# RMSNorm inside a two-layer trunk kernel: the second token half's inverse root is formed on all 128 partitions

### What is the reference?

```python
def modulated(j, y):
    return _rmsnorm(y, g[j]) * (1 + mod[:, :, 3 * j + 1]) + mod[:, :, 3 * j]
# _rmsnorm(y, g) = y / sqrt(mean(y * y) + 1e-6) * g, for each token

x = x + 0.5 * mod[:, :, 2] * _swiglu(modulated(0, x), ffn_w_in[l, 0], ffn_w_out[l, 0])
h = modulated(1, x)
...
x = x + mod[:, :, 5] * out
x = x + 0.5 * mod[:, :, 8] * _swiglu(modulated(2, x), ffn_w_in[l, 1], ffn_w_out[l, 1])
```

### What does the change do?

For the second half of norms 1 to 5, one fp32 product of a 128 x 128 matrix of ones with the 320 columns of `ss` puts every token's sum on all partitions. ScalarE takes the root of these 128 x 320 sums and writes it over `ss`, and VectorE takes the reciprocal in place in two parts of 160 columns, the first after the scaling of tiles 6 and 7 of the first half, the second after the low part of tile 5. The three column sums, the three spreading products and ScalarE's copy of the second half are gone. The first half is as before.

```diff
             def first_double(f, n):
 
                 plain_parts(f, 0, range(2), range(2))
-                half_sums(n, 1)
-                plain_parts(f, 0, range(2, HK), range(2))
-                spread_inverse(n, 1)
-                plain_parts(f, 0, range(HK, KT), range(2))
+                wide_sums(n, 1)
+                plain_parts(f, 0, range(2, KT), range(2))
                 plain_parts(f, 1, range(KT), range(2))
...
-            def half_sums(n, hf):
+            def wide_sums(n, hf):
 
                 pe.wait_ge(square_added, half_squares(n, hf))
+                pe.matmul(spread_of[hf], ones[:, :], ss[:, half_of(hf)], start=True, stop=True).then_inc(sums_ready, 1)
...
+            def wide_root(n, hf):
 
                 act.wait_ge(sums_ready, TT + norms_before(n, hf) + 1)
-                act.activation(rms[:, hf, :], token_sums[hf], ACT.Sqrt, scale=1.0 / D, bias=eps[:, 0:1])\
+                act.activation(ss[:, half_of(hf)], spread_of[hf], ACT.Sqrt, scale=1.0 / D, bias=eps[:, 0:1])\
                     .then_inc(rms_ready, 1)
 
-            def keep_inverse_of(n, hf):
-
-                act.wait_ge(inverse_spread, 2 * n + hf + 1)
-                act.activation(ss[:, half_of(hf)], inverse_of[hf], ACT.Copy).then_inc(inverse_kept_in[hf], 1)
...
-                root(n, 1)
+                wide_root(n, 1)
                 split_hi(unit, "mix")
                 shifted(HK, 0)
                 for kt in range(HK, KT):
-                    if kt == HK + 2:
-                        keep_inverse_of(n, 1)
...
+
+                if part == 0:
+                    dve.wait_ge(rms_ready, 1 + norms_before(n, 1) + 1)
+                cols = slice(HALF + part * HALF // INVERSE_PARTS, HALF + (part + 1) * HALF // INVERSE_PARTS)
+                dve.reciprocal(ss[:, cols], ss[:, cols]).then_inc(inverse_ready, 1)
...
             def scale_half(n, view, kts, hf):
 
-                if n == 0 or hf == 1:
-                    dve.wait_ge(inverse_kept_in[hf], n + 1 if hf == 1 else 1)
+                narrow = n > 0 and hf == 0 and n not in WIDE_FIRST
+                if n == 0:
+                    dve.wait_ge(inverse_kept_in[hf], 1)
+                elif narrow:
+                    dve.wait_ge(inverse_spread, spreads_until(n))
                 else:
-                    dve.wait_ge(inverse_spread, 2 * n + 1)
-                inverse = ss[:, half_of(hf)] if n == 0 or hf == 1 else inverse_of[hf]
+                    dve.wait_ge(inverse_ready, inverses_until(n, hf))
+                inverse = spread_of[hf] if narrow else ss[:, half_of(hf)]
                 dve.tensor_tensor(view, x[:, kts, half_of(hf)],
                                   inverse.unsqueeze(1).to_broadcast([P, kts.stop - kts.start, HALF]), ALU.mult).then_inc(scaled_ready, kts.stop - kts.start)
...
-                invert(n, 1)
                 scale(slice(6, 8), 0)
+                invert_second(n, 0)
                 split_lo_part(unit, 0)
                 low(slice(4, 5), 0)
                 split_lo_part(unit, 1)
                 low(slice(5, 6), 0)
+                invert_second(n, 1)
                 scale(slice(0, 2), 1)
                 low(slice(6, 7), 0)
...
-                invert(n, 1)
-                scale_form(n, f, slice(6, 8), 0)
+                scale(slice(6, 8), 0)
+                invert_second(n, 0)
                 item_lo(f, 0, 2)
                 low(slice(4, 5), 0)
                 item_lo(f, 0, 3)
                 low(slice(5, 6), 0)
+                invert_second(n, 1)
                 scale(slice(0, 2), 1)
```

More of the change, by code:

```diff
@@ L116, in trunk @@
         den = place("den", [P, C_HEADS])
-        rms = place("rms", [P, 2, len(SUM_TILES)])
+        rms = place("rms", [P, len(SUM_TILES)])
         x_rms = place("x_rms", [P, TT])
@@ L152, in trunk @@
         SUM_BANK = (6, 7)
-        token_sums = [bank[b][:, HALF:HALF + len(SUM_TILES)] for b in SUM_BANK]
-        inverse_of = [bank[b][:, 0:HALF] for b in SUM_BANK]
+        token_sums = bank[SUM_BANK[0]][:, HALF:HALF + len(SUM_TILES)]
+        spread_of = [bank[b][:, 0:HALF] for b in SUM_BANK]
         consts_in = sem("consts_in")
@@ L821, in norms_before, with inverses_until, spreads_until @@
             return 2 * (n - 1) + hf
+        WIDE_FIRST = ()
+        INVERSE_PARTS = 2
+        def inverses_until(n, hf):
+            return 1 + (1 + INVERSE_PARTS) * (n - 1) + (1 + INVERSE_PARTS if hf == 1 else 1)
+        def spreads_until(n):
+            return 2 + sum(m not in WIDE_FIRST for m in range(1, n + 1))
         HALF_PIECES = (((0, slice(0, T_CTX)), (1, slice(T_CTX, HALF))), ((1, slice(0, HALF)),))
@@ L1370, in mod_step, with narrow_sums, spread_inverse, out_part @@
                     acc_sums(f, kind)
-            def half_sums(n, hf):
+            def wide_sums(n, hf):
                 pe.wait_ge(square_added, half_squares(n, hf))
+                pe.matmul(spread_of[hf], ones[:, :], ss[:, half_of(hf)], start=True, stop=True).then_inc(sums_ready, 1)
+            def narrow_sums(n):
+                pe.wait_ge(square_added, half_squares(n, 0))
                 for i, (first, _, _) in enumerate(SUM_TILES):
-                    t0 = hf * HALF + first
-                    ins = pe.matmul(token_sums[hf][:, i:i + 1], ss[:, t0:t0 + P], ones[:, 0:1], start=True, stop=True)
+                    ins = pe.matmul(token_sums[:, i:i + 1], ss[:, first:first + P], ones[:, 0:1], start=True, stop=True)
                 ins.then_inc(sums_ready, 1)
-            def spread_inverse(n, hf):
-                pe.wait_ge(inverse_ready, 1 + norms_before(n, hf) + 1)
+            def spread_inverse(n):
+                pe.wait_ge(inverse_ready, inverses_until(n, 0))
                 for i, (first, r0, r1) in enumerate(SUM_TILES):
-                    ins = pe.matmul(inverse_of[hf][:, first + r0:first + r1], rms[r0:r1, hf, i:i + 1].to_broadcast([r1 - r0, P]),
+                    ins = pe.matmul(spread_of[0][:, first + r0:first + r1], rms[r0:r1, i:i + 1].to_broadcast([r1 - r0, P]),
                                     ident[r0:r1, r0:r1], start=True, stop=True)
                 ins.then_inc(inverse_spread, 1)
-            def out_part(f, c, u, hf, midway=None):
+            def out_part(f, c, u, hf, steps={}):
                 n, q = CHUNKS[c], out_slot(c, u)
                 for k in range(n):
-                    if midway is not None and k == 2:
-                        midway()
+                    if k in steps:
+                        steps[k]()
                     ins = split_product([(bank[out_banks(u)[hf]][:, 0:HALF], (slice(None), half_of(hf)))],
@@ L1405, in out_tail @@
                 out_part(f, c, KT - 2, 1).then_inc(w_used, 1)
-                half_sums(n, 0)
-                out_part(f, c, KT - 1, 1, lambda: spread_inverse(n, 0)).then_inc(w_used, 1)
+                narrow_sums(n)
+                out_part(f, c, KT - 1, 1, {2: lambda: spread_inverse(n)}).then_inc(w_used, 1)
             def turn_out(kt, tiles=range(TT)):
@@ L1490, in tail_pair, with part @@
                 pe.wait_ge(lo_ready, unit + 1)
-                def part(i, hf, midway=None):
+                def part(i, hf, steps={}):
                     for k in range(KT):
-                        if midway is not None and k == 2:
-                            midway()
+                        if k in steps:
+                            steps[k]()
                         ins = split_product([(bank[TAIL_BANKS[i][hf]][:, 0:HALF], (slice(None), k, half_of(hf)))],
@@ L1503, in tail_pair @@
                 part(0, 1).then_inc(out_ready, 1)
-                half_sums(n, 0)
-                part(1, 1, lambda: spread_inverse(n, 0)).then_inc(w_used, 1)
+                narrow_sums(n)
+                part(1, 1, {2: lambda: spread_inverse(n)}).then_inc(w_used, 1)
             def wide_part(unit, group, t, second):
@@ L1537, in fresh_token_units @@
                     if kt == 2:
-                        half_sums(1, 1)
-                    elif kt == HK - 1:
-                        spread_inverse(1, 1)
+                        wide_sums(1, 1)
                     mix_products(0, grains_at(EVEN_GRAINS, kt))
@@ L1768, in fresh_pairs @@
                                 if kt == 2:
-                                    half_sums(4, 1)
-                                elif kt == HK - 1:
-                                    spread_inverse(4, 1)
+                                    wide_sums(4, 1)
                                 mix_products(1, grains_at(ODD_GRAINS, kt))
@@ L2102, in spread_first @@
                     if t0 < t1:
-                        ins = pe.matmul(inverse_of[hf][:, t0 - hf * HALF:t1 - hf * HALF], x_rms[:, t:t + 1].to_broadcast([P, P]),
+                        ins = pe.matmul(spread_of[hf][:, t0 - hf * HALF:t1 - hf * HALF], x_rms[:, t:t + 1].to_broadcast([P, P]),
                                         ident[:, t0 - t * P:t1 - t * P], start=True, stop=True)
@@ L2188, in sqrt_table, with root, keep_first_inverse @@
```

(44 more changed lines are left out.)

### What does the profiler show before the change?

One profiled execution on the slowest core, in us unless ns is written; L12 is line 12 of the kernel. 1 busy time (PEld: TensorE's weight loads), 2 busy tenths in 40 slices (PEclk: granted clock), 3 DMA queues, 4 the chain that ended last, 5 costly groups with the idle time before them and its releaser, 6 DMA issues.

```text
span 2315.6 us, 39357 instructions
## 1 busy us (share of the span) xinstructions
PE 2298.5 (99%) x16336; PEld 2220.4 (96%) x16336; DVE 1600.5 (69%) x2391; ACT 979.2 (42%) x1567; POOL 30.6 (1%) x44
## 2 busy tenths in 40 slices
PE   8999999999999999999999999999999999999999
PEld 8999999988889999999999999999998999999999
DVE  6886776658867876776587767676765668467473
ACT  5433423443656523414364144144545455244242
POOL 0000000000001000000010000000000010000000
PEclk9999999999999999999999999999999999999999
DMA  9352554421101252444215444324133012322122
GB/s 303 128 164 83 190 164 144 148 90 55 58 20 55 92 164 95 143 128 146 92 55 183 128 146 133 105 83 161 55 107 98 19 55 79 104 73 94 58 95 74
DMA packets 200267, 252.89 MB, mean 109 GB/s; under 512 B 13122, under 2 KB 174746, under 8 KB 199962
## 3 DMA queue, kind: packets, MB, share of 16 engines
q1 hardware_dynamic: 199666, 250.20, 32.9%
q10 hardware_dynamic: 424, 0.18, 0.0%
HBM read 245.76 MB, written 3.28 MB: 108 GB/s over the span
## 4 chain that ended last, share of the span: by engine, by line
PE 92%; DVE 3%; ACT 2%; DMA 2%; issue 1%; SPq 1%; POOL 0%; DVEq 0%; ACTq 0%
PE banks L1184 80%; PE banks L1337 1%; PE banks L1514 1%; PE banks L1516 1%; PE banks L1515 1%; DMA w_raw<-ffn_w_in 1%; PE banks L1661 1%; PE banks L1673 1%; PE banks L1688 1%; DMA mod_first<-w_mod 1%; ACT w_hi L2163 1%; DVE w_lo L2885 0%; SPq L1145 0%; SPq L942 0%; DVE w_raw L2906 0%
## 5 line engine op out<-in xcount | busy, mean ns | idle before, releaser
L1184 PE MATMUL banks<-b_hi,w_hi 128*128 128x320 f32 x2496 | 776.8, 311 | 3.7 <-DVE work L3251 2.2
L1184 PE MATMUL banks<-b_hi,w_lo 128*128 128x320 f32 x2496 | 772.4, 309 | 0.0
L1184 PE MATMUL banks<-b_lo,w_hi 128*128 128x320 f32 x2496 | 772.2, 309 | 0.0
L2163 ACT ACTIVATE w_hi<-w_raw 128x1024 fp32r<-128x1024 f32 x317 | 332.5, 1056 | 424.1 <-PE banks L1184 236.2
L2885 DVE TENSOR_TENSOR w_lo<-w_raw,w_hi 128x1024 fp32r<-128x1024 f32 x317 | 387.3, 1224 | 163.4 <-ACT w_hi L2163 161.8
L1184 PEld LDWEIGHTS banks<-b_hi,w_hi 128*128 128x128 f32 x2496 | 468.7, 188 | 16.4 <-issue 10.6
L1184 PEld LDWEIGHTS banks<-b_lo,w_hi 128*128 128x128 f32 x2496 | 468.8, 188 | 0.0
L1184 PEld LDWEIGHTS banks<-b_hi,w_lo 128*128 128x128 f32 x2496 | 468.7, 188 | 0.0
L1184 PE MATMUL banks<-hid_hi,w_hi 128*128 128x320 f32 x1664 | 400.4, 312 | 0.5 <-DVE hid_lo L3189 0.5
L1184 PE MATMUL banks<-hid_hi,w_lo 128*128 128x320 f32 x1664 | 396.6, 309 | 0.0
L1184 PE MATMUL banks<-hid_lo,w_hi 128*128 128x320 f32 x1664 | 396.5, 309 | 0.0
(11 more groups left out here) (383 smaller groups left out, 2422.8 us busy)
## 6 DMA issues: line engine op xcount, KB each, us to landing
w_raw<-ffn_w_in SPq DMA_DIRECT2D x176, 512.0 KB, 4.8
mod_grain<-w_mod SPq DMA_DIRECT2D x78, 512.0 KB, 5.8
w_raw<-ffn_w_out SPq DMA_DIRECT2D x64, 512.0 KB, 4.4
last_grain<-w_mod SPq DMA_DIRECT2D x40, 512.0 KB, 5.1
w_raw<-ffn_w_out SPq DMA_DIRECT2D x32, 384.0 KB, 3.7
w_raw<-w_in_odd SPq DMA_DIRECT2D x20, 512.0 KB, 4.6
mod_first<-w_mod SPq DMA_DIRECT2D x6, 1024.0 KB, 11.8
w_raw<-w_in_even SPq DMA_DIRECT2D x12, 512.0 KB, 6.0
```

The lines of the kernel that those rows point to most:

```text
L1184: ins = pe.matmul(o, w3[w], v3[v][cols], start=first and i == 0, stop=last and i == 2, skip_group_check=onto_read)
L2163: act.activation(ring_in(w_hi, in_slot(f, d, t)), operand(d, t), ACT.Copy).then_inc(hi_ready, 1)
```

### How fast was the old version?

| | before |
|---|---|
| time, median of 3 runs | 2317.88 us (2317.43 to 2319.32) |
| the profiled execution's own time | 2317.71 us |
| its span in the trace | 2315.6 us |
| PE (TensorE products) busy | 2298.5 us (99%) |
| DVE (VectorE) busy | 1600.5 us (69%) |
| ACT (ScalarE) busy | 979.2 us (42%) |
| granted TensorE clock, share of full | 1.0 |

### What was expected?

TensorE, busy 99% of the span, was taken to bound the kernel. FFN norms -0.9, norm 1 +0.7 and norm 4 -0.3 summed to -0.5 us, so 2317.4 us, range 2314.6 to 2320.0.

### Did it help?

Change in run time: +0.19%.

| | before | after |
|---|---|---|
| median, 18 runs each | 2316.97 us (2315.85 to 2319.32) | 2321.69 us (2319.45 to 2324.19) |
| ratio after/before, 95% interval | | 1.0019 (1.0012 to 1.0027) |
| profiled execution, its span | 2317.71, 2315.6 us | 2319.68, 2317.8 us |
| PE, DVE, ACT busy | 2298.5, 1600.5, 979.2 us | 2296.5, 1609.9, 978.7 us |
| granted TensorE clock | 1.0 | 1.0 |

The kernel became slower by 0.19%; the medians differ by 4.7 us. TensorE has 2 us less to do and VectorE 9 us more. The two profiled executions differ by 2.0 us only (2317.71 and 2319.68 us): the one after the change is among the fastest of its 18 runs, so the traces show less of the loss than the medians.

The account below looks back on a forecast made before the run.

Parts of the forecast that it names:

- TensorE's saving: Per norm on TensorE: sums and spread removed, about 1.65 us, new product 0.4 to 0.65 us; gain about 1.1 us if never waiting.
- The reciprocals: On VectorE, second half of each norm: 6.0 ns a column, 160 columns an estimated 1.1 us, 2.2 us for both parts.
- the first falls into idle time: The first reciprocal falls mostly into VectorE's idle time around the root, 0.80 us in norm 5.
- the terms of the norms: Change per norm: FFN norms gain about 0.3 us, three times; norm 1 loses 0.7 us; norm 4 gains about 0.3 us.
- low parts 6 and 7 end 0.2 us earlier: FFN norms: these low parts, ending at 1887.97 before the change and wanted at 1888.15, end only about 0.2 us earlier.
- the 0.3 us that it counted for each FFN norm: FFN norms: about 0.3 us of TensorE's 1.1 us gain remains, three times.
- low part 6 near 494.1 us: Norm 1: with both reciprocals, low part 6, wanted at 493.38, ends near 494.1, so TensorE loses 0.7 us.
- a gain because of more products per tile: Norm 4: more products per tile, so a gain of about 0.3 us.
- the sum ended too early: The forecast's sum, -0.9 + 0.7 - 0.3 = -0.5 us, has terms for the five norms only.
- The way to slower that was named: All five norms: whole second reciprocal, 1.1 us, lands on TensorE, about 2323.4 us; slower by over 0.2% had chance 0.04.
- its band of 0.2%: Whole kernel: time within 0.2% of before, chance 0.89; faster by over 0.2% 0.07, slower 0.04.

### Why was the prediction wrong?

**The main cause.** The change made the kernel slower by 0.19% (2316.97 to 2321.69 us) because the second of the two reciprocals over 128 x 160 values, 1.15 us on VectorE, stands in a full stretch of VectorE's queue, ahead of the low parts of tiles 6 and 7, the scaling of the second half and the weight splits behind it. Two kernels show it that differ in the size of the reciprocals alone (in both the root gives 1, so they leave out the normalisation of the second half). With the second reciprocal shortened to one column the kernel took 2316.31 us, with the first one shortened in its place 2321.20 us. The second reciprocal is worth 4.9 us, 1.0 us on average for each of five norms.

**TensorE's saving was sized right and is not a gain.** The prediction saved about 1.1 us per norm on TensorE; the traces show 1.12 us. But with both reciprocals shortened to one column the kernel took 2316.21 us, not to be told from the kernel before (ratio 0.9986 to 1.0004), where five times 1.12 us would have given 5.6 us. In the FFN norms 0.55 us of the 1.12 us came through in that trace: TensorE then waits for the low half of the weights that are split behind the root (0.29 us of idle time in norm 5). In norm 1 nothing did, it lost 0.27 us.

**The reciprocals were sized right, too.** Estimated 1.1 us each from 128x3 and 128x50, measured 1.15 us. That the first falls into idle time was right: its 0.1 us in all is within the noise. The Trainium skill, "VectorE: DVE Perf Modes", section "First, the fixed hardware budget", says that the reciprocal runs as an iterated divide with a repeat count of 8; it gives no time, and no run here shows the count. What the trace shows is 6.2 ns a column ((1148 - 174)/157, from 128x160 and 128x3) against 1.05 ns for a subtraction ((827 - 490)/320, from 128x640 and 128x320), 5.9 times as much.

**The first step that failed: the terms of the norms.** The prediction gave +0.7 us to norm 1, -0.3 us to norm 4 and -0.3 us to each FFN norm, -0.5 us in all. Set against the trace before, product by product, the five norms show +1.26, +0.22 and -0.05 us each, +1.34 us in all: 1.84 us more. A part of this, in the FFN norms nearly all, is the longer root over 320 columns, which the prediction doesn't count: the weight split stands behind it in ScalarE's queue, and VectorE's low parts behind the split. In norm 5, before the change:

```profile
1880.29 0.27 ACT L2193 ACTIVATE rms<-banks,eps 128x3 f32<-128x3 f32 x1 [1.03 <-PE banks L1377]
1880.45 1.05 ACT L2163 ACTIVATE w_hi<-w_raw 128x1024 fp32r<-128x1024 f32 x1
```

```profile
1887.14 0.83 DVE L3060 TENSOR_TENSOR b_lo<-z_b,b_hi 128x640 fp32r<-128x640 f32 x1 [1.05 <-ACT b_hi L2277]
```

and after it:

```profile
1881.28 0.53 ACT L2207 ACTIVATE ss<-banks,eps 128x320 f32<-128x320 f32 x1 [1.01 <-PE banks L1384]
1881.71 1.05 ACT L2172 ACTIVATE w_hi<-w_raw 128x1024 fp32r<-128x1024 f32 x1
```

```profile
1888.22 0.82 DVE L3081 TENSOR_TENSOR b_lo<-z_b,b_hi 128x640 fp32r<-128x640 f32 x1
```

The execution after the change is 1.02 us late when norm 5's sums begin. On the clock of the kernel before, the root starts at 1880.26 us and the weight split behind it at 1880.69 in place of 1880.45 us, 0.24 us late. The prediction had low parts 6 and 7 end 0.2 us earlier than the 1887.97 us of the kernel before; they ended at 1889.04, on that clock 1888.02 us, 0.05 us later. So 0.25 us of the 0.3 us that it counted for each FFN norm was missing. In norm 1, where the execution was 1.38 us early, it had low part 6 near 494.1 us on the clock of the kernel before; it ended about 494.4 us, with the split there again 0.24 us late (486.84 in place of 486.60 us). Tile 6's product started at 494.57 us, 1.19 us after it had been wanted. In norm 4, for which it saw a gain because of more products per tile, TensorE waited twice for low parts (0.33 and 0.57 us). That the root's 0.27 us passes on in full is read from the starts; no run shortened the root alone.

**The second step that failed: the sum ended too early.** The prediction stopped at the first half's low parts and put what follows at nothing, without a reason. The products of the stretches behind the three FFN norms come 0.28, 0.45 and 0.83 us later still, 1.56 us, more than the five norms' own 1.34 us. VectorE's queue stays late there. Behind norm 5 the low halves of the weights start 0.39 us later than before the change from 1902 us on and 0.63 us later from 1932 us on (less the 1.02 us above), and TensorE follows: 0.27 us late at 1917, 0.48 at 1940, 0.79 at 1955 us. With the second reciprocal shortened the same splits start 0.58 us earlier than before the change up to 1925 us, 0.35 us earlier from 1932 us on. The waits of TensorE's weight loads behind norm 5 (1900 to 1962 us), which the kernel before doesn't have there, after the change:

```profile
PEld banks L1195 <- DVE w_lo L2895: 0.6, 2, 0.3
PEld banks L1195 <- issue: 0.3, 2, 0.2
```

Behind norms 2 and 3 the kernel before has waits of this kind, too. With all of TensorE's old products kept and only the two reciprocals added, the kernel took 2320.18 us, and its trace lost 2.1 us (0.75 + 0.91 + 0.48) in these stretches.

**The way to slower that was named** was the second reciprocal on TensorE in all five norms, 1.1 us each, at 2323.4 us. This is close to what happened, at 1.0 us each, but only 3.1 of the 4.9 us lie in the norms, the rest behind them. The prediction gave slower by over 0.2% a chance of 0.04; its terms for the FFN norms took the second reciprocal as covered by VectorE's waits. Its range (2314.6 to 2320.0 us) was missed. The 0.19% is just inside its band of 0.2%, but that is luck of the limit: the interval (0.12 to 0.27%) is clear of no difference.

**What stays open.** Norms and stretches behind them add up to 2.9 us in the two traces, the medians differ by 4.7 us (by the ratio's interval 2.8 to 6.3). For the second reciprocal alone the same places add up to 4.9 us (1.32 + 1.77 in the norms, and 2.30 - 0.47 behind), as the medians do. With the change made in the FFN norms only, the kernel took 2320.13 us, about 3 us over the kernel before, of which its trace shows 0.63 us at these places. What the kernel gains or loses elsewhere from run to run, up to 3.25 us in one stretch, was not settled. Moving the second reciprocal behind the low parts is no way out: with that the kernel took 2328.14 us. Reciprocals on fewer columns, or on another engine, were not tried.

### What carries over to other kernels?

With TensorE 99% busy, work taken from it was still a gain only as far as the engine that feeds it came earlier, too: here 1.12 us saved per norm gave 0.55 us at best. Before a reciprocal goes from 128 x 3 to 128 x 320, price it by the column and look at its place in the queue: the same 1.15 us cost next to nothing in five waits and 4.9 us in five full stretches. Price the work beside it as well: the root was 0.27 us longer, and the weight split behind it started 0.24 us later in norms 1 and 5. And follow a longer queue past the first wait that it meets: here TensorE still lost time 30 to 80 us behind.

### What did the runs show of the hardware that was not expected?

- One fp32 product of 128x128 ones with 320 columns held TensorE's stream for 0.54 us all told, less than three column sums of one column each (0.66 us).
- ScalarE's root over 128x320 from PSUM took 0.53 us, a plain copy of the same 128x320 0.43 us, the root of 128x3 0.26 us.
- VectorE's reciprocal of 128x160 took 1.15 us, 6.2 ns a column, 5.9 times a subtraction's 1.05 ns.
